# One block for the opening, and split operands in the four output projections

## What was changed

Two things are done. The blocks of the opening become one class `Opening`, run in the same block as the first two feed-forwards: each engine waits for what it needs by semaphore, the loads stand in another order (constants, six chunks, the context, chunks 6 to 9, the two condition rows, chunks 10 to 13, then the other inputs), and the modulation of the context is shared by ScalarE and VectorE. And `Linear` keeps its first weight chunk in whole float32 products, while the other three chunks and the input are split and multiplied in three passes; the two token halves of the first column half come first, and the first split of the next feed-forward moves between the second and the third bank of the tail. Some semaphores are renamed, too.

```diff
 class Tail:
-    def dve(self, dve):
+    def dve(self, dve, first_of=None):
...
-        for n, (t, half) in enumerate(BANK_ORDER):
+        for n, (t, half) in enumerate(self.order):
...
             step(nc.vector.bn_stats(s["stats"][:, t, half, :], x[:, t, sl]))
+            if n == 1 and first_of is not None:
+                first_of.dve_first(dve)
...
 class FeedForward:
+        elif self.before is not None:
+            act.wait_ge(core.used.sem, self.before.first + 2)
         raw = core.weight(act, self.first)
         core.nc.scalar.copy(self.f["wsplit"][:, 0, 0, :], raw).then_inc(self.split_hi.sem, 1)
...
+            if c == 1 and self.opening is not None:
+                act.wait_ge(self.opening.vectors_loaded.sem, self.opening.vectors_loaded.base + 32)
+                for v, _ in self.opening.vectors:
+                    nc.scalar.activation(v, v, ACT.Silu).then_inc(self.vector_ready.sem, 1)
...
 class Linear:
+        tail.order = [(0, 0), (1, 0), (0, 1), (1, 1)]
+        tail.ready = [(y, y.base + 1), (core.used, self.first + 2), (y, y.base + 2), (core.used, self.first + 4)]
...
     def pe(self, pe, nxt=None):
+        def whole(tt):
+            w = core.weight(pe, self.first)
+            for k in range(4):
+                last = nc.tensor.matmul(core.ps[2 * tt][:, :], h[:, k, tt * P:tt * P + P], w[:, k * 512:k * 512 + 512],
+                                        start=(k == 0), stop=False)
+            return last
+        def split(tt, c):
+            pe.wait_ge(self.w_lo.sem, self.w_lo.base + c)
+            w = wsplit[:, c - 1, :, :]
+            for i in range(4):
+                k = 4 * (c % 2) + i
+                pe.wait_ge(self.h_lo.sem, self.h_lo.base + (k + 4) % DT + 1)
+                for y, x in ((0, 0), (0, 1), (1, 0)):
+                    last = nc.tensor.matmul(core.ps[2 * tt + c // 2][:, :], hs[:, k, y, tt * P:tt * P + P],
+                                            w[:, x, i * 512:i * 512 + 512], start=(c == 2 and i == 0 and x + y == 0),
+                                            stop=(c % 2 == 1 and i == 3 and y == 1))
+            return last
+        whole(0)
+        whole(1).then_inc(core.used.sem, 1)
         tail.pe_spread(pe, 4)
-        for tt in range(TT):
-            for half in range(2):
-                for c in (2 * half, 2 * half + 1):
-                    w = core.weight(pe, self.first + c)
-                    for i in range(4):
-                        k = 4 * (c % 2) + i
-                        last = nc.tensor.matmul(core.ps[2 * tt + half][:, :], h[:, k, tt * P:tt * P + P],
-                                                w[:, i * 512:i * 512 + 512], start=(k == 0), stop=(k == DT - 1))
...
+        split(0, 1).then_inc(tail.y_ready.sem, 1)
+        split(1, 1).then_inc(core.used.sem, 1)
+        split(0, 2)
+        split(0, 3).then_inc(tail.y_ready.sem, 1)
+        split(1, 2).then_inc(core.used.sem, 1)
+        split(1, 3).then_inc(core.used.sem, 1)
...
     def act(self, act, nxt=None):
+        for k in range(4, DT):
+            h_hi(k)
+        w_hi(1)
+        for k in range(4):
+            h_hi(k)
+        w_hi(2), w_hi(3)
         self.tail.act_spread(act, 4)
...
     def dve(self, dve, nxt=None):
         self.tail.dve_column(dve)
+        for k in range(4, DT):
+            h_lo(k)
+        w_lo(1)
+        for k in range(4):
+            h_lo(k)
+        w_lo(2), w_lo(3)
         self.tail.dve_coefficients(dve)
         if nxt is not None:
             nxt.tail.dve_column(dve)
-            nxt.dve_first(dve)
-        self.tail.dve(dve)
+        self.tail.dve(dve, nxt)
...
+class Opening:
...
+    def sp(self, sp):
+        core = self.core
+        for dst, src in self.now:
+            sp.dma_start(dst, src).then_inc(self.inputs.sem, 16)
+        core.load_range(sp, 0, NSLOT)
+        sp.dma_start(*self.soon).then_inc(self.h_loaded.sem, 16)
+        core.load_range(sp, NSLOT, self.n + 2)
+        for dst, src in self.vectors:
+            sp.dma_start(dst, src).then_inc(self.vectors_loaded.sem, 16)
+        core.load_range(sp, self.n + 2, self.n + NSLOT)
+        for dst, src in self.later:
+            sp.dma_start(dst, src).then_inc(self.late_loaded.sem, 16)
...
+    def act(self, act, nxt=None):
+        core, nc = self.core, self.core.nc
+        act.wait_ge(self.inputs.sem, self.inputs.base + 16 * len(self.now))
+        act.wait_ge(self.cleared.sem, self.cleared.base + 1)
+        for v in range(2):
+            nc.scalar.activation(self.cpad[:, :, v], self.c_cols[v], ACT.Silu).then_inc(self.silu.sem, 1)
+        for c in range(self.n):
+            act.wait_ge(core.used.sem, self.first + c + 1)
+            if c >= 2:
+                act.wait_ge(self.turned.sem, self.turned.base + c - 1)
+            nc.scalar.copy(self.partial[:, c % 2, :], core.ps[4 + c % 2][:, 0:2 * P]).then_inc(self.copied.sem, 1)
+        nxt.act_first(act)
+        act.wait_ge(self.h_loaded.sem, self.h_loaded.base + 16)
+        act.wait_ge(self.steps.sem, self.steps.base + 2)
+        for k in range(1, DT, 2):
+            nc.scalar.activation(self.h[:, k, :], self.h[:, k, :], ACT.Identity, scale=self.scale_1[:, k:k + 1],
+                                 bias=self.mod[:, k:k + 1, 1]).then_inc(self.h_act.sem, 1)
...
 def program(nc, a, out):
-                load(core, [(cols[:, :], a["cols"]), (selector[:, :], a["selector"]), (consts[:, :, :], a["consts"])],
...
-                silus([(cpad[:, :, 0], core.col("c")), (cpad[:, :, 1], core.col("c_ctx"))])
-                modulation(core, cpad, core.col("mod_b0"), mods[0], 0, 8, partial)
-                derive([(scale_1, vec(0, 1, 1), ALU.add, 1.0)])
-                arrive(core)
-                modulate(hf, hf, scale_1, vec(0, 0, 1))
-                silus([(crow[(0, 0)], crow[(0, 0)]), (crow[(0, 1)], crow[(0, 1)])])
+                opening = Opening(core, cpad, (core.col("c"), core.col("c_ctx")), core.col("mod_b0"), mods[0], partial, hf, scale_1,
...
-                run(core, ctx_ffn, FeedForward(core, hf, f, tail, sides_of(1, crow), before=ctx_ffn))
+                run(core, opening, ctx_ffn, FeedForward(core, hf, f, tail, sides_of(1, crow), before=ctx_ffn))
```

More of the change, by code:

```diff
@@ L188, in __init__ @@
         self.stored = core.counter("output_stored")
-        self.ready = [(self.y_ready, self.y_ready.base + n + 1) for n in range(4)]
+        self.order, self.ready = BANK_ORDER, [(self.y_ready, self.y_ready.base + n + 1) for n in range(4)]
     def sp_rows(self, sp):
@@ L399, with __init__ @@
 class FeedForward:
-    def __init__(self, core, h, f, tail, sides=None, refresh=None, modulate=None, vector=None, before=None):
+    def __init__(self, core, h, f, tail, sides=None, refresh=None, modulate=None, vector=None, before=None,
+                 opening=None):
+        self.opening = opening
         self.core, self.h, self.f, self.tail, self.sides, self.refresh = core, h, f, tail, sides, refresh
@@ L418, in __init__ @@
         self.modulated = take("ffn_modulated", DT + 1 if modulate else 0)
-        self.vector_loaded, self.vector_ready = take("vector_loaded", 16 if vector else 0), take("vector_ready", 1 if vector else 0)
+        self.vector_loaded, self.vector_ready = take("vector_loaded", 16 if vector else 0), take("vector_ready", 2 if opening else 1 if vector else 0)
     def sp(self, sp):
@@ L539, in act_h @@
     def act_h(self, act, k):
+        if self.opening is not None:
+            self.opening.h_wait(act, k)
         if self.before is not None and not self.own_h:
@@ L547, in dve_h @@
         dve.wait_ge(self.h_hi.sem, self.h_hi.base + k + 1)
+        if self.opening is not None:
+            self.opening.h_wait(dve, k)
         if self.before is not None and not self.own_h:
@@ L566, in act @@
         if before is None:
-            self.act_first(act)
+            if self.opening is None:
+                self.act_first(act)
             for k in range(DT):
@@ L592, in act @@
                     act.wait_ge(before.tail.y_ready.sem, before.tail.y_ready.base + 4)
+            elif before is not None:
+                act.wait_ge(core.used.sem, before.first + c + 2)
             nc.scalar.copy(wsplit[:, c % S, 0, :], raw).then_inc(self.split_hi.sem, 1)
@@ L633, in modulation_rows @@
             vectors = sides["jobs"][n]
+            if n == 0 and self.opening is not None:
+                dve.wait_ge(self.vector_ready.sem, self.vector_ready.base + 2)
             if n == 0 and self.vector:
@@ L648, in modulate @@
             if part == 0:
+                late = self.opening.late_loaded
+                dve.wait_ge(late.sem, late.base + 16 * len(self.opening.later))
                 nc.vector.tensor_scalar(f["scale_in"], scale, 1.0, None, ALU.add).then_inc(self.modulated.sem, 1)
@@ L657, in dve @@
                 tail.dve_column(dve)
-            self.dve_first(dve)
+            if self.opening is None:
+                self.dve_first(dve)
             for k in range(DT):
@@ L705, with __init__ @@
```

(121 more changed lines are left out.)

46 lines of the change are left out of this document (17 added, 29 removed).

## What the kernel has to compute

```python
def swiglu_2(u, w1, w3, w2):
    return (jax.nn.silu(u @ w1) * (u @ w3)) @ w2
...
    sh1, sc1, g1, sh2, sc2, g2 = jnp.split((silu_c @ mod_w[i] + mod_b[i])[:, None, :], 6, axis=-1)
    a = modulate_2(h, norm1_w[i], sh1, sc1)
...
    # the mixers end in an output projection, [256, 1024] @ [1024, 1024]:
    return z.astype(a.dtype) @ w_out
...
    h = h + g1 * m
    h = h + g2 * swiglu_2(modulate_2(h, norm2_w[i], sh2, sc2), ffn_w1[i], ffn_w3[i], ffn_w2[i])
```

## Where the time went without the edit

| what | us |
|---|---|
| time, median of 3 (lowest to highest) | 2383.28 (2383.04 to 2384.22) |
| the profiled execution's own time | 2381.33 |
| its span | 2379.5 |
| PE busy | 2187.7 (92%) |
| VectorE busy | 1521.4 (64%) |
| ScalarE busy | 857.8 (36%) |
| mean granted TensorE clock | 0.957 of full speed |

### One profiled run, no edit

The page is one execution under the profiler, slowest core; times in us unless marked ns, Lnnn a source line. Parts: engine busy times, 40 slices in busy tenths (PEclk is TensorE's granted clock), DMA queues, the critical chain, the costliest instruction groups (busy, mean ns, idle before and its releaser), DMA issues. The chain is left out here.

```text
span 2379.5 us, 36268 instructions
## 1 busy us (share of the span) xinstructions
PE 2187.7 (92%) x15352; PEld 1898.2 (80%) x15352; DVE 1521.4 (64%) x2286; ACT 857.8 (36%) x1214; POOL 0.2 (0%) x4
## 2 busy tenths in 40 slices
PE   3999999899999999989995899788899989999998
PEld 2999899777799899958994688687599965656997
DVE  1977877546687888737875345475477744654545
ACT  2434434216434443324443442442153411014342
POOL 0000000000000000000000000000000000000000
PEclk8999999999999999999997999899899988999999
DMA  8766588320688588608884112100278741204551
GB/s 353 293 241 254 221 320 315 144 103 32 250 313 328 214 349 339 265 20 318 321 313 157 37 71 89 54 4 2 68 276 318 299 162 71 89 0 154 191 193 37
DMA packets 65744, 450.74 MB, mean 189 GB/s; under 512 B 8023, under 2 KB 9240, under 8 KB 12696
## 3 DMA queue, kind: packets, MB, share of 16 engines
q1 hardware_dynamic: 65624, 449.09, 49.5%
HBM read 448.01 MB, written 1.05 MB: 189 GB/s over the span
## 5 line engine op out<-in xcount | busy, mean ns | idle before, releaser
L460 PEld LDWEIGHTS banks<-ffn_h_split,ffn_weights_split 128*128 128x128 f32 x7392 | 907.0, 194 | 25.8 <-DVE ffn_weights_split L533 11.7
L460 PE MATMUL banks<-ffn_h_split,ffn_weights_split 128*128 128x256 f32 x7392 | 911.0, 285 | 17.8 <-DVE ffn_h_split L550 17.7
L678 DVE TENSOR_TENSOR ffn_weights_split<-weight_ring,ffn_weights_split 128x2048 fp32r<-128x2048 f32 x224 | 512.2, 2289 | 237.1 <-ACT ffn_weights_split L593 237.0
L593 ACT CAST ffn_weights_split<-weight_ring 128x2048 fp32r<-128x2048 f32 x224 | 425.6, 1903 | 168.0 <-PE banks L475 168.0
L475 PE MATMUL banks<-ffn_weights_split,ffn_hidden_split 128*128 128x512 f32 x1512 | 354.7, 390 | 0.0
L475 PEld LDWEIGHTS banks<-ffn_weights_split,ffn_hidden_split 128*128 128x128 f32 x1512 | 279.9, 188 | 55.5
L564 ACT ACTIVATE ffn_arena<-banks 128x256 f32<-128x256 f32 x154 | 59.1, 384 | 526.7 <-PE banks L460 526.6
L641 DVE CUSTOM_DVE_ANT_0 weight_ring<-weight_ring,first_arena,cols 128x1024 f32<-128x1024 f32 x200 | 245.4, 1281 | 0.0
L796 PE MATMUL banks<-h,weight_ring 128*128 128x256 f32 x544 | 128.5, 398 | 7.7 <-PEq L84 7.7
L796 PEld LDWEIGHTS banks<-h,weight_ring 128*128 128x128 f32 x544 | 108.5, 201 | 31.2 <-issue 15.6
L627 DVE TENSOR_TENSOR ffn_arena<-banks,ffn_arena 128x256 f32<-128x256 f32 x154 | 65.0, 422 | 48.7 <-ACT ffn_arena L564 48.7
(11 more groups left out here) (334 smaller groups left out, 2074.5 us busy)
## 6 DMA issues: line engine op xcount, KB each, us to landing
weight_ring<-in_weights SPq DMA_DIRECT2D x407, 1024.0 KB, 4.9
first_arena<-in_norm_rows SPq DMA_DIRECT2D x12, 512.0 KB, 6.7
first_arena<-in_c_rows SPq DMA_DIRECT2D x4, 512.0 KB, 5.8
h<-in_ctx SPq DMA_DIRECT2D x1, 1024.0 KB
first_arena<-in_x SPq DMA_DIRECT2D x1, 1024.0 KB
first_arena<-in_ctx_rows SPq DMA_DIRECT2D x1, 1024.0 KB
x<-in_x_rows SPq DMA_DIRECT2D x1, 1024.0 KB
recurrent_arena<-in_ctx SPq DMA_DIRECT2D x1, 1024.0 KB, 4.9
```

What stands on the lines that cost most here:

```text
L460: last = nc.tensor.matmul(bank[:, half * T:half * T + T], w[:, x, sl], hs[:, k, y, :], start=(k == 0 and x + y == 0), stop=(k == DT - 1 an ...
L593: nc.scalar.copy(wsplit[:, c % S, 0, :], raw).then_inc(self.split_hi.sem, 1)
L678: nc.vector.tensor_tensor(wsplit[:, c % S, 1, :], core.wbuf[:, (self.first + at(c)) % NSLOT, :], wsplit[:, c % S, 0, :].bitcast(F32), ALU. ...
```

## Timing with the edit

The edit saved 1.6% of the run time.

The kernel after the change takes 2342.5 us (median of 4, 2340.85 to 2345.21); the kernel before, run again beside it, 2383.16 (2376.46 to 2384.22). The ratio is 0.9836 with a 95% interval of 0.9816 to 0.9857: 39 us less, between 34 and 44. The prediction was 2351 us with a range of 2342 to 2362.

The account below looks back on a forecast made before the run. TensorE's chain was taken to set the end in both changed places. From 2383.3 us, 15 for the opening and 17 for the projections came off, giving 2351 us, range 2342 to 2362.

Parts of the forecast that it names:

- 15 for the opening: Opening: first feed-forward matmul 19 us earlier, less 4 us for a first down-projection chunk behind the late inputs; 15 us kept.
- 17 for the projections: Four output projections: three passes for 24 of 32 full-precision products and a slightly earlier start save 4.3 us each, 17 us.
- the first feed-forward matmul at 37.5 us: Opening: chunks 0 to 7, context and constants in by 29 us, so this matmul comes at about 37.5 us, 19 us earlier.
- took back 4 us of 19: First down projection: could start at 62 us, but its chunk lands at 62 behind late inputs, split some 4 us later.
- 369 GB/s: Opening loads: rate used to put 9.9 MB in by 29 us and 22 MB in by 62 us.
- landing at 62: First down projection's weight chunk: behind the late inputs, 22 MB into the stream, so in at 62 us.
- 3.8 us per projection: Output projections: 24 products at 0.704 us in three passes against 0.863 whole save 3.8 us each, 5 at full clock.
- 0.5 more from the earlier start: Output projections: a slightly earlier start brings the saving to 4.3 us in each of four.
- the eight whole products and the gate spread cover the first: Output projections: eight whole products, 6.9 us, and the spread hide the first split, whose subtraction takes 2.29 us.
- 5.6 was foretold: Output projections: token half 0 complete 5.6 us before the end, enough for its normalization, so the tail stays the same.
- The way to slower: Split passes: half clock, 0.47 us each, loses 52 us over four projections; 2420 us with the opening's 15; slower 0.03.

## Review

### Why the prediction was right in direction, and 8.5 us too high

The kernel went from 2383 to 2342.5 us, ratio 0.9836 (0.9816 to 0.9857), 39 us less (34 to 44). There are two causes of about equal size: an opening that works as its loads arrive, and three passes in place of each full float32 product in the output projections. With the new opening alone it was 18.6 us faster (12 to 25), with the new projections alone 17.1 (12 to 22); the 35.7 together lie within the interval of the whole. The prediction took off 32 us, 15 for the opening and 17 for the projections, which is less than that interval holds; that the time still fell inside its range, by half a microsecond, was luck.

**The opening starts at the pace of the loads.** The prediction put the first feed-forward matmul at 37.5 us; it came at 37.23, from 56.87. With the rest of the new opening kept, but the late inputs and the condition rows loaded ahead of weight chunk 6 again, TensorE began at 8.86 us and then waited 14.59 us for that chunk, and the feed-forward began at 49.93 and ended at 240.62. At the end of the first feed-forward, of 16.4 us the order of the loads brings 9.8 and the rest 6.6. The early start by itself brought nothing against the kernel before: the modulation ended at 45.3 us in both. The 6.6 come from the step behind it, where the first feed-forward product followed after 4.61 us and not after 11.60. The missing barriers, the shared modulation of the context and the earlier first split all lie in that step, and no run parts them. The Trainium skill, "DMA: Bandwidth & Descriptors", section "Queues, rings and completion order", states that on each DMA engine descriptors are consumed in ring order. The trace agrees: with 4.8 MB more ahead of chunk 6 (the late inputs and the condition rows) its use moved from 26.08 to 38.78 us.

**What the opening gives back.** The prediction let the first down projection's chunk stand behind the late inputs, took back 4 us of 19, and kept 15. The cause is there, but the loss came at another place. ScalarE waited 3.39 us for that chunk, and yet the first down product came 25.66 us after the first feed-forward product, just as it did with these inputs issued later, when no such wait was left. TensorE stood still only after 12 of the 24 down products, for 1.94 us, waiting for VectorE's split of the hidden values. With the late inputs issued later that wait vanished too, and the feed-forward took 191.35 us where it had taken 193.60: 2.2 us and not 4. A further 1.0 us the prediction did not have: in the first 25 us of its feed-forward TensorE did 187 products where it had done 194, with the late inputs ahead or not. The chunk was less late than reckoned because the prediction worked with 369 GB/s, a mean over the first 57 us of the kernel before that holds the start and the pauses. With the loads queued without gap the rate is 418 GB/s, and the cast of that chunk began at 57.97 us where the prediction had it landing at 62. The Trainium skill, "DMA: Bandwidth & Descriptors", section "Specifications", gives 435 GB/s as the ceiling of the fabric and about 358 GB/s as the limit of HBM for one core; the stretch at 418 is near the first and above the second, which did not bind here.

**What the opening is worth.** Three traces have this opening with these loads: the kernel after, one whose projections keep whole float32 products in the new order, and one with the opening alone. They end the first feed-forward 16.4, 15.2 and 14.6 us earlier than the profiled execution before, so the 15 were well placed. In the last of the three, the wait in the first down projection cost more: 2.44 us, and the 12 products behind it took 4.44 us where they took 3.03. But the prediction read the old opening from one trace. In the only other trace with the old opening, that of the kernel with the new projections alone, the first feed-forward ended at 253.57 us and not at 247.26; against that the new opening gains 20.9 to 22.7 us. The 18.6 us measured with the new opening alone lie between the two. How often the old opening takes the longer form is not shown.

**Three passes for one float32 product.** The prediction priced a pass at 0.235 us and a whole product at 0.863, and saved 3.8 us per projection, with 0.5 more from the earlier start. Measured, 72 passes take 16.61 us, 0.231 each, and the 24 products that they replace take 20.77 us when they are left whole in the same order: 4.2 us. From the mixer to the feed-forward the passes save 17.5 us over the four projections, and the new order with its earlier start half a microsecond in all: 18.1 for four at like clock, against the 17 foretold. So the passes gave more than reckoned and the start less, and the two misses partly cancel. No row of the passes waits for a split: the eight whole products and the gate spread cover the first, as predicted. Token half 0 came 5.4 us before the end, where 5.6 was foretold, and the tail kept its length: 7.65 us from the last product to the feed-forward, before and after. The Trainium skill, "FP8 and Floating Point Precision", section "TensorE Precision Notes", counts four passes through the array for a float32 product; here one costs 0.863 / 0.231 = 3.7 passes.

**What the sum left out.** Between the profiled spans of the kernels before and after lie 40.5 us; 16.4 are the opening and 19.5 the projections. The other 4.5 or so the prediction did not have. Of them 2.7 are in the recurrent mixer, and the change did not make them: late in its solve the granted clock was 0.90 in the trace before and 1.00 in the trace after, and three other kernels with the new projections, two of them with the new opening as well, spent 411.7 to 411.9 us in that mixer, about as long as the kernel before with 411.2. The rest, 1.8 us in all other stretches together, stays open. Of the projections' 19.5, too, 1.7 us are a slower clock in the fourth projection of the kernel before: its gate spread and its products took 2.61 and 28.79 us at a granted clock of 0.95, those of the first 2.05 and 27.63 at 1.00. A point forecast cannot know these; a range must be wide enough for them, and this one began at 2342, half a microsecond below the measured time.

The way to slower, that the clock halves during the passes, did not occur: the passes take 16.6 us in each of the four projections, and in the first the granted clock of that stretch was 1.00.

### What to carry to other kernels

In a phase that runs at the pace of the loads, count the bytes that stand ahead of the piece needed next: taking 4.8 MB out of its way was worth 9.8 us here. An earlier start alone was worth nothing while that piece came as late as before, against the old opening in its shorter form. And a float32 product in three passes of split operands pays by about a fifth of its time, provided that the splits are hidden behind products that need none; the first chunk, left whole, and the gate spread gave the other engines 8.7 us for that. To judge such a change, compare stage by stage at the same landmarks, in more than one trace of the kernel before: slower stretches elsewhere added 2.7 us in the mixer and 1.7 in one projection to the difference of two traces here, and the old opening with its first feed-forward differed by 6.3 us between two traces.

### What the runs showed of the hardware

The old opening has two lengths. A modulation chunk of 16 products took 1.07 us in the first trace before and 1.93 in the kernel that has the old opening with the new projections; these are its rows, in that order.

```profile
31.53 1.07 PE L833 MATMUL banks<-weight_ring,ffn_arena 128*32 128x256 f32 x16
```

```profile
44.11 1.93 PE L890 MATMUL banks<-weight_ring,ffn_arena 128*32 128x256 f32 x16
```

In the second, the modulation began at 28.36 us and not at 25.97, as SyncE was done issuing loads 2.4 us later, and took 22.3 us and not 19.3; so the first feed-forward product came at 62.24 us and not at 56.87. In the new opening TensorE waits for chunk 6 even when the chunks ahead of it are slow (1.54 us in the kernel after, whose chunks 3 to 5 took 1.93 us or more each), so these cost nothing there, and in four traces with the new load order that product came between 37.20 and 38.72 us.

The granted clock on record does not always tell the two paces apart. The rows are a stretch of the fast chunks, one of the slow chunks with the old opening, and one of the slow chunks in the kernel after; the clock is the figure behind the five engines.

```profile
29.99:35.67 5.68, 5.68 (x78) 3.30 (x77) 0.00 (x0) 1.12 (x3) 0.00 (x0) 1.00 1.04 392
```

```profile
28.40:50.70 22.30, 22.25 (x160) 12.42 (x160) 0.01 (x1) 2.98 (x8) 0.00 (x0) 1.00 1.02 416
```

```profile
16.00:25.00 9.00, 8.49 (x60) 4.57 (x60) 0.00 (x0) 1.12 (x3) 0.00 (x0) 0.50 1.01 422
```

Chunks of 1.07 us stand in the first, chunks of 1.93 us in the other two. The second reads 1.00, full speed, like the first, while the same products take 1.8 times as long; the third reads 0.50, the lower level of 1.2 GHz. Where record and durations differ, as in the second, the durations tell what the products cost.
